# Five weight buffers of the first experts loaded beside the router's norm, gate's rows turned between the halves of w_down's products

## The edit

The five blocks that `moe1` loaded first (up 1, down 0, gate 2, up 2, down 1) are issued in the block of the router's norm, behind its small loads, into slots that now lie at a fixed place near the end of the arena; the router's scratch is laid out anew below them. They count on semaphores of their own, which SyncE passes on to the loop's semaphores when it enters `moe1`; in a further pass the five are loaded there as before. In the step, the turning of the next expert's gate rows goes between the two halves of w_down's products, and that of its up rows stays behind them.

```diff
--- before.py
+++ after.py
@@ -1488,9 +1488,20 @@
 
 
         C = Arena(self.arena_t, self.A.end - 2 * KT * CTX - CTX - 232, self.A.end)
+        B = Arena(self.arena_t, C.at - 5 * 4096, C.at)
+        self.expert_slots = [B.take(4096) for _ in range(5)]
+        self.expert_pre = [self.lasting_sem(f"moe1_preloaded{i}") for i in range(5)]
         self.c2h, c2raw, self.c2rstd = C.take(KT, CTX), C.take(KT, CTX), C.take(CTX)
         self.c2raw = c2raw
-        xin, c2sq, eps = A.take(2, D), A.take(KT, CTX), A.take(1)
+        x_at = A.at
+        xin = A.take(2, D)
+        norm_at = A.at
+        A.take(SEQ)
+        c2sq = A.take(KT, CTX)
+        A.take(KT)
+        eps_at = A.at
+        eps = A.take(1)
+        assert A.at <= self.A.end - 2 * KT * CTX - CTX - 232 - 5 * 4096
         xl, c2turned, c2squared, c2summed, eps_set = (S("context_loaded"), S("context_turned"), S("context_squared"),
                                                       S("context_summed"), S("eps_set"))
 
@@ -1504,6 +1515,10 @@
                 sp.dma_start(br[:, 0:N_GRP], d["b_group"].partition_broadcast(P)).then_inc(loaded, 16)
                 sp.dma_start(br[:, N_GRP:n], d["b_router"].partition_broadcast(P)).then_inc(loaded, 16)
                 sp.dma_start(iota, d["k_iota"][:, 0:CAP]).then_inc(loaded, 16)
+                for b in range(3, 8):
+                    w, e = self.moe1_block(b)
+                    sp.dma_start(self.expert_slots[b - 3].rearrange("p (k c) -> p k c", c=D if w == "down" else 512),
+                                 self.moe1_rows()[w][e]).then_inc(self.expert_pre[b - 3], 16)
 
         def turn_context(pe):
             pe.wait_ge(xl, 32)
@@ -1516,8 +1531,9 @@
             for b in range(4):
                 act.wait_ge(c2turned, 2 * b + 2)
                 act.activation(c2raw[:, 2 * b:2 * b + 2, :], ps[:, 4 + b, :].rearrange("p (k t) -> p k t", k=2), ACT.Copy)
-        self.norm_modulate("norm2", self.xT, self.h2, self.P_("norm2"), self.mod1[:, 32:40, 0], self.mod1[:, 24:32, 0], A,
-                           pe_after=turn_context, beside=loads, act_before=keep_context)
+        self.norm_modulate("norm2", self.xT, self.h2, self.P_("norm2"), self.mod1[:, 32:40, 0], self.mod1[:, 24:32, 0],
+                           Arena(self.arena_t, norm_at, eps_at), pe_after=turn_context, beside=loads, act_before=keep_context)
+        A = Arena(self.arena_t, x_at, norm_at)
         lg, e, e2, pri = A.take(2, n), A.take(2, N_EXP), A.take(2, N_EXP), A.take(2, N_EXP)
         oh1, oh2, comb = A.take(2, N_EXP), A.take(2, N_EXP), self.wgt
         gh, gex = A.take(2, N_GRP), A.take(2, N_GRP)
@@ -1635,6 +1651,16 @@
                 dve.wait_ge(rk, 2)
 
                 dve.tensor_scalar(self.rounds, most, 1.0 / CAP, (CAP - 1.0) / CAP - 0.5 + 0.5 / CAP, ALU.mult, ALU.add)
+
+    def moe1_rows(self):
+        return {w: self.d["w_" + w].rearrange("e (p k) f -> e p k f", p=P) for w in ("gate", "up", "down")}
+
+    def moe1_block(self, b):
+
+        if b < 2:
+            return ("gate", "up")[b], 0
+        e, t = divmod(b - 2, 3)
+        return ("gate", "up", "down")[t] if e < N_EXP - 1 else "down", e + (t < 2 and e < N_EXP - 1)
 
     def moe1(self):
         nc, d, ps = self.nc, self.d, self.ps
@@ -1656,16 +1682,10 @@
             def _(sp):
                 held.extend(self.ring.hand_over(sp))
                 sp.sem_inc(again, 48)
-        slots = held + [A.take(4096) for _ in range(n_slots - 3)]
+        assert A.at <= self.A.end - 2 * KT * CTX - CTX - 232 - 5 * 4096
+        slots = held + self.expert_slots
         rounds = nc.values_load(self.rounds[0:1, 0:1], min_val=1, max_val=SEQ // CAP)
-        src = {w: d["w_" + w].rearrange("e (p k) f -> e p k f", p=P) for w in ("gate", "up", "down")}
-
-
-        def block_at(b):
-            if b < 2:
-                return ("gate", "up")[b], 0
-            e, t = divmod(b - 2, 3)
-            return ("gate", "up", "down")[t] if e < N_EXP - 1 else "down", e + (t < 2 and e < N_EXP - 1)
+        src, block_at = self.moe1_rows(), self.moe1_block
         n_blocks = 3 * N_EXP
         at = {block_at(b): b for b in range(n_blocks)}
         mat = lambda b, w: slots[b % n_slots].rearrange("p (k c) -> p k c", c=D if w == "down" else 512)
@@ -1684,11 +1704,16 @@
             with nc.Block() as block:
                 @block.sync
                 def _(sp):
-                    for b in range(3, n_slots):
-                        w, e = block_at(b)
-                        sp.dma_start(mat(b, w), src[w][e]).then_inc(loaded[b], 16)
+
+                    with sp.If(again_at > 0):
+                        for b in range(3, n_slots):
+                            w, e = block_at(b)
+                            sp.dma_start(mat(b, w), src[w][e]).then_inc(self.expert_pre[b - 3], 16)
                     sp.wait_ge(again, again_at * 48 + 48)
                     for b in range(3):
+                        sp.sem_inc(loaded[b], 16)
+                    for b in range(3, n_slots):
+                        sp.wait_ge(self.expert_pre[b - 3], again_at * 16 + 16)
                         sp.sem_inc(loaded[b], 16)
                     per = 3 * per_turn
                     with sp.Fori(0, turns) as it:
@@ -1753,11 +1778,13 @@
                             pe.wait_ge(ukept, it * per_turn + e)
                         quarters(it, "up", e, 1)
 
-                    def turn(it, e):
+                    def turn_gate(it, e):
                         pe.wait_ge(pkept, it * per_turn + (e + 1))
                         pe.wait_ge(gkept, it * per_turn + (e + 1))
                         for f in range(4):
                             pe.matmul(ps[:, 2, f * CAP:(f + 1) * CAP], gq[:, f * P:(f + 1) * P], stack, start=True, stop=True)
+
+                    def turn_up(it, e):
                         pe.wait_ge(ukept, it * per_turn + (e + 1))
                         for f in range(4):
                             ins = pe.matmul(ps[:, 2, (4 + f) * CAP:(5 + f) * CAP], uq[:, f * P:(f + 1) * P], stack, start=True, stop=True)
@@ -1788,10 +1815,13 @@
                         if e < last:
                             prepare(it, e + 1, rows=e + 1 < N_EXP - group)
                             gate_up(it, e + 1)
+
                         down(it, e, 0)
+                        if e < last:
+                            turn_gate(it, e + 1)
                         down(it, e, 1)
                         if e < last:
-                            turn(it, e + 1)
+                            turn_up(it, e + 1)
                         scatter(it, e)
                     pe.wait_ge(zeroed, 1)
                     for b in range(4):
@@ -1805,7 +1835,8 @@
                             ins.then_inc(x0made, 1)
                     prepare(0, 0)
                     gate_up(0, 0)
-                    turn(0, 0)
+                    turn_gate(0, 0)
+                    turn_up(0, 0)
                     with pe.Fori(0, turns) as it:
                         for j in range(per_turn):
                             step(it, j)
```

## The computation

```python
def hier_moe(h, w_group, b_group, w_router, b_router, w_gate, w_up, w_down):
    bsz, t, d = h.shape                       # 1, 256, 1024
    tok = h.reshape(bsz * t, d)
    g_logits = (tok @ w_group + b_group).astype(jnp.float32)
    g_idx = jnp.argmax(g_logits, axis=-1)
    g_w = jnp.max(jax.nn.softmax(g_logits, axis=-1), axis=-1, keepdims=True)
    e_logits = (tok @ w_router + b_router).astype(jnp.float32).reshape(n_tok, N_GROUPS, EXPERTS_PER_GROUP)
    ...
    top_v, top_i = lax.top_k(e_logits, TOP_K)          # 2 of 32 experts
    ...
    out = jnp.zeros_like(tok)
    for e in range(N_EXPERTS):
        a = jax.nn.silu(tok @ w_gate[e]) * (tok @ w_up[e])     # 1024 x 512 each
        out = out + combine[:, e:e + 1] * (a @ w_down[e])      # 512 x 1024
    return out.reshape(bsz, t, d)

def first_block(...):
    ...
        x = x + g1 * mix_lat
        h2 = rms_norm(x, norm2_g[l]) * (1.0 + sc2) + sh2
        x = x + g2 * hier_moe(h2, w_group[l], ..., w_down[l])
    ...
    return rms_norm(x, final_norm_g)

def reference(x, c, ctx, ...):
    x = first_block(x, c, ctx, c_ctx, ...)
    return second_block(x, c_2, ctx_2, c_ctx_2, ...)   # a second mixer and 16 experts
```

## The kernel as it stood

| what | value |
|---|---|
| time, median of three runs | 2407.6 us |
| profiled execution: its own time, its span | 2402.69 us, 2400.9 us |
| TensorE busy (share of the span) | 2085.4 us (87%) |
| HBM read over the span | 561.62 MB |
| norm of the router begins; its last small load is issued | 860.8 us; 869.95 us |
| gate products of expert 0, 1 and 31 begin | 907.82, 917.15 and 1346.67 us |
| VectorE ends the stage; the next stage's first weight load is issued | 1368.2 us; 1370.67 us |

### One profiled run, no edit

The page is one execution under the profiler, slowest core; times in us unless marked ns, Lnnn a source line. Parts: engine busy times, 40 slices in busy tenths (PEclk is TensorE's granted clock), DMA queues, the critical chain, the costliest instruction groups (busy, mean ns, idle before and its releaser), DMA issues. The chain is left out here.

```text
span 2400.9 us, 26942 instructions
## 1 busy us (share of the span) xinstructions
PE 2085.4 (87%) x11064; PEld 1376.7 (57%) x11064; DVE 810.2 (34%) x1720; ACT 358.3 (15%) x599; POOL 136.4 (6%) x201
## 2 busy tenths in 40 slices
PE   6988998995899979888888799779999699888875
PEld 3477467642688865545455485547888555444433
DVE  4267157376744131111111224574111321111102
ACT  1122023001210031111111211102110211000001
POOL 0004004100100000000000100022000000000000
PEclk9999999986999989999999999889999799988987
DMA  8240250222077339999999922101424689999993
GB/s 318 105 176 1 92 201 1 84 102 106 15 284 262 140 100 430 430 429 432 429 432 428 396 90 70 70 1 47 140 88 160 276 339 428 428 429 428 428 429 159
DMA packets 112076, 564.16 MB, mean 235 GB/s; under 512 B 11037, under 2 KB 17889, under 8 KB 86885
## 3 DMA queue, kind: packets, MB, share of 16 engines
q1 hardware_dynamic: 111566, 562.56, 58.0%
q10 hardware_dynamic: 407, 0.13, 0.0%
HBM read 561.62 MB, written 1.05 MB: 234 GB/s over the span
## 5 line engine op out<-in xcount | busy, mean ns | idle before, releaser
L652 PE MATMUL ps<-arena 128*128 128x256 f32 (+1 forms) x2560 | 694.7, 432 | 29.4 <-PEq L336 15.4
L652 PEld LDWEIGHTS ps<-arena 128*128 128x128 f32 x2560 | 487.8, 192 | 227.2 <-issue 168.3
L2623 PE MATMUL ps<-arena 128*32 128x512 f32 x1024 | 140.3, 670 | 38.0 <-DMA arena<-in_w_e_up 33.8
L1953 PE MATMUL ps<-arena 128*128 128x256 f32 (+1 forms) x448 | 130.3, 452 | 5.9 <-DMA arena<-in_w_in 4.3
L1740 PE MATMUL ps<-arena 128*32 128x512 f32 x1024 | 123.6, 599 | 9.1 <-issue 9.0
L1782 PE MATMUL ps<-arena 128*128 128x256 f32 x512 | 127.6, 405 | 0.7 <-ACT arena L1830 0.7
L592 DVE SCALAR_TENSOR_TENSOR arena<-arena 128x512 f32<-128x512 f32 x168 | 123.8, 751 | 4.6
L1953 PEld LDWEIGHTS ps<-arena 128*128 128x128 f32 x448 | 86.6, 195 | 48.7 <-issue 34.1
L1782 PEld LDWEIGHTS ps<-arena 128*128 128x128 f32 x512 | 101.2, 203 | 16.1 <-ACT arena L1830 1.6
L2623 PEld LDWEIGHTS ps<-arena 128*32 128x32 f32 x1024 | 29.8, 117 | 126.2 <-issue 88.7
L1773 PE MATMUL ps<-arena 128*32 128x512 f32 x512 | 68.2, 603 | 32.3 <-ACT arena L1830 22.7
(11 more groups left out here) (422 smaller groups left out, 2396.2 us busy)
## 6 DMA issues: line engine op xcount, KB each, us to landing
arena<-in_w_gate SPq DMA_DIRECT2D x34, 2048.0 KB, 25.5
arena<-in_w_in SPq DMA_DIRECT2D x33, 2048.0 KB, 7.8
arena<-in_w_up SPq DMA_DIRECT2D x33, 2048.0 KB, 27.0
arena<-in_w_down SPq DMA_DIRECT2D x32, 2048.0 KB, 23.4
arena<-in_w_e_gate SPq DMA_DIRECT2D x32, 2048.0 KB, 28.2
arena<-in_w_e_up SPq DMA_DIRECT2D x32, 2048.0 KB, 25.1
arena<-in_w_e_down SPq DMA_DIRECT2D x32, 2048.0 KB, 33.4
arena<-in_w_ada SPq DMA_DIRECT2D x12, 2048.0 KB, 9.1
```

Of the source, the lines that this page charges most:

```text
L652: ins = pe.matmul(self.ps[:, n % NBANK, 0:cols], lhsT(w, k), rhs(w, k), start=k == 0, stop=k == kt - 1)
L1953: ins = pe.matmul(ps[:, n % NBANK, 0:TOK if kind == "b" else SEQ], w[:, k, t % 4 * P:(t % 4 + 1) * P], cols[kind](k), start=k == 0, stop=k ...
L2623: ins = pe.matmul(ps[q * CAP:(q + 1) * CAP, n, :], xe[e // pair % 2][:, 4 * h + q, e % pair * CAP:(e % pair + 1) * CAP], mat(b)[:, q, n * ...
```

## Forecast, written ahead of the run

TensorE at about 13.6 us an expert would leave the transfers, at 14.7 us, to bind. The stream's 12.7 us, less about 1 us, gave a gain of about 11.6 us: 2396 us, between 2390 and 2403 us.

## Timing with the edit

The edit hardly moved the run time (-0.41%).

The median fell from 2405.59 to 2395.5 us (six runs each; the first three of those before had given 2407.6). The ratio is 0.9959 with a 95% interval of 0.9947 to 0.9972, so the change gains 10 us, or 0.4%.

A forecast was written before the change was run, and what follows sets the result against it.

The forecast's parts named there:

- the preloading would decide how much of TensorE's gain is seen: Expert stage: TensorE alone would allow 22 us, but the earlier transfers allow about 11.6 us, and the smaller figure counts.
- the stream would bind afterwards: Expert loop after the change: TensorE needs about 13.6 us an expert, so the weight transfers at 14.7 us set the pace.
- how much earlier the stream ends: Weight transfers of the expert stage: they end 910.04 less 897.30, or 12.7 us, earlier, about 11.6 us after a deduction.
- a slow start: First expert: buffer slots come free slowly there, so about 1 us is taken off the 12.7 us.
- The hold-up beside the router: Router: 10.5 MB of early weights delay small loads and code; counted only in the slower outcome of 2416 us.
- way to a slower time: Whole kernel: early weights hold up the router and loop start, and denser products lower TensorE's clock: 2416 us.
- TensorE's share: Between w_down's halves: turning fills the 0.71 us eviction wait, 31 times, or 22 us, for TensorE alone.
- the path to the next stage's load: End of the expert stage: the next stage's first transfer waits behind the weight stream and moves earlier with it.

## Afterwards

### Why the prediction was right, and the step of it that was wrong

**The main cause.** Before the change TensorE's step (14.32 us an expert on average, 14.07 in undisturbed steps) and the stream of weight transfers (92 blocks in 454.05 us, so 4.94 us a block and 14.8 us for an expert's three, with a head start of a few blocks) ended the stage together: TensorE waited for a w_down once, for 0.54 us, at the last but one. The end of the stage shows the two limits as well: VectorE was done at 1368.2 us, the last transfers at about 1370 us. Each part of the change takes away one of the two limits. With the preloading alone the kernel took 2401.2 us, with the split of the turning alone 2404.2 us, beside 2405.6 us before on the same chip; both together took 2395.5 us beside 2405.6. By the medians the parts give 4.3 us (95% interval of the ratio 0.9971 to 0.9999) and 1.3 us (0.9981 to 1.0009, no difference) alone and 10.1 us (0.9947 to 0.9972) together. That the preloading would decide how much of TensorE's gain is seen, and that the stream would bind afterwards, was forecast and held: after the change TensorE waits 11 times, 16.5 us in all, for w_down, and with half of each w_down transferred those waits are gone and the kernel takes 2369.0 us.

**The step that was wrong: how much earlier the stream ends.** The prediction took the time from the old first issue (897.30 us) to the first freed slot (910.04) as the gain, 12.7 us, less about 1 us for a slow start, and so forecast 11.6 us. But that time is a cost: the queues have nothing to do in it. The gain is the five blocks that no longer follow, less this idle time. By the numbers at hand that would have been 5 times 4.90, or 24.5 us, less 12.7, or 11.8 us. The two agree only because the idle time happens to be about half of the five blocks' time; with three blocks, or with a longer wait for the first slot, the sum would have gone wrong. Measured from the begin of the router's norm: the stream that carries the rest of the weights starts 13.98 us later than before (50.52 us against 36.54), it has 5 blocks of 4.94 us or 24.7 us less to carry, and it loses about 1 us (87 blocks take 430.37 us where 87 times 4.935 is 429.4), as forecast for the slots that come free slowly in the first expert: from 915 to 935 us the queues carry 405 GB/s on average, later 430. 24.7 less 13.98 less 1.0 is 9.7 us, and the last but one w_down is used 9.70 us earlier.

**The hold-up beside the router isn't shown.** The prediction put it at nothing, and had it only in its way to a slower time. The stage up to the first expert did get 1.23 us longer (norm's begin to first gate products, 47.06 to 48.29 us). But with the split alone, which issues no weights beside the router, it was 48.12 us. So the preloading costs 0.2 us at most there by these executions. What the longer ones share is a lower clock: from 880 to 890 us the granted clock is 0.63 before and 0.50 both with the whole change and with the split alone.

**TensorE's share: the mechanism was right, the size was not.** The wait of 0.71 us for the eviction is gone from the step, and the scatter didn't inherit it, as forecast: half of the turning covers each eviction. The step fell by 0.77 us to 13.30 us. The Trainium skill says in its page Perfetto Trace Analysis, section Matmuls, that independent groups of products should go to different PSUM banks, so that one's eviction overlaps the next's products. The trace agrees: the two halves share a bank, and 0.71 us of each step was the price; here other work, and not another bank, fills it. But the 22 us that the prediction allowed TensorE alone were too few. With half of each w_down transferred the kernel fell by 36.5 us, and the time from expert 1 to expert 31 by 32.9 us: 23 us from the shorter step and 10 us from a clock that stayed at 1.00.

**The second step that was wrong: the path to the next stage's load.** The load was forecast to move with the stream. Before, it did follow it: VectorE ended the stage at 1368.2 us, the last transfers ended at about 1370 us, SyncE waited 0.7 us for them, and the load went out at 1370.67. After, the last transfers end at about 1362 us, VectorE at 1363.93, and the load goes out at 1365.76 with the first work of the other engines. So the engines' path through the last experts had become the longer one, and the load went out 6.3 us earlier, not 9.7. Behind the wait of 2.57 us for the last but one w_down TensorE ran at half clock, and the scatter that follows took 6.29 us for 3.70. That is one execution, and how often the last expert falls into such a stretch stays open. Of its 7.3 us, 6.3 are this stage's, and the rest of the kernel behind the load took 2.4 us less (1027.8 for 1030.2), less the 1.4 us by which the norm began later. Where the 2.4 us come from isn't shown, and so the 10.1 us of the medians aren't traced to the stage in full.

**The way to a slower time** held that denser products would lower the clock. The opposite came: from 940 to 1150 us, with the step at 13.30 us and one wait for a w_down, of 0.37 us, the granted clock is 1.00 where it was 0.97 before.

### What to carry to other kernels

When the engine and the transfers both look full, work out when each would end alone: if the two lie within some microseconds, a change to one of them shows little, and they have to be relieved together. The worth of an early load is the transfer time taken out of the stream less the time in which the queues then stand idle because every buffer is full; of five blocks loaded ahead here, 24.7 us, only 9.7 us came out. And look at the granted clock when a short wait recurs in every step: here 23 us came from the shorter step and 10 us more from a clock that no longer fell, though no run shows apart that the wait made it fall.

### What the runs showed that was not expected

TensorE's clock followed its waits. In the kernel with both parts, the scatters that ran at half clock (1.2 GHz in place of 2.4, 6.2 to 6.5 us for 3.70) are at 1202.30, 1305.24 and 1349.40 us, and each comes after a wait of 1.57, 2.58 and 2.57 us for w_down in the same expert's step. The two longest of the eleven waits are among these; the other eight, up to 1.96 us, had no such scatter behind them. With the split alone six steps took 17.25 to 19.45 us for 13.3, each with a wait for w_down of 1.06 to 2.51 us in it, and its five other waits, up to 1.53 us, had no such step. So the length of a wait alone doesn't decide it. With the preloading alone, which has no such wait but the 0.71 us in every step, six scatters ran slow, one in every fourth expert; three of them:

```profile
1045.09 5.16 PE L1809 MATMUL ps<-arena 128*128 128x256 f32 x16
...
1103.17 5.14 PE L1809 MATMUL ps<-arena 128*128 128x256 f32 x16
...
1161.17 5.15 PE L1809 MATMUL ps<-arena 128*128 128x256 f32 x16
```

They are 58.08 and 58.00 us apart where four undisturbed steps take 56.3 us, so each costs 1.7 to 1.8 us. With neither kind of wait (half of each w_down transferred) no scatter of the loop ran slow. The granted clocks fit this: 0.97 before from 940 to 1150 us, 1.00 after in the same stretch, 0.95 after from 1150 to 1340 us with the waits for w_down, and 1.00 over both with half of each w_down transferred. The Trainium skill says in its page Perfetto Trace Analysis, section Matmul Optimizations, that the matmul engine scales its power with its use, so that products should go back to back in batches. These granted clocks agree with it. Since the waits and the clock were changed together in these runs, that the gaps lower the clock is read from what went before each fall, and no run changed the clock alone.
